# Eight spare U row buffers in the free weight slots, and U asked three groups ahead

### Which function is being tuned?

```python
def peer_ffn(h, wq, subkeys, u, v):           # u, v: 16384 rows of 1024 floats
    ...
    top, pos = lax.top_k(cand, PEER_TOPK)
    eidx = jnp.take_along_axis(cidx, pos, axis=-1)
    gate = jax.nn.softmax(top, axis=-1).astype(h.dtype)
    ...
    def block(args):                          # 128 tokens, 128 chosen experts each
        hk, ek, gk = args
        act = jax.nn.gelu(jnp.einsum('ted,td->te', u[ek], hk), approximate=False)
        return jnp.einsum('te,ted->td', gk * act, v[ek])
```

### What does the change do?

The two weight slots are cut into eight buffers of 4 KB a partition and added to the U buffers: 14 in layer 0, 16 in layer 1. They are used from the first group asked after the last product of the projection until 12 (layer 0) or 16 (layer 1) gathers before the end; before and behind, only a layer's own buffers serve. U is asked three groups ahead of the loop's counter in both layers. A buffer is chosen as the one used longest ago. SyncE asks for the next stage's first two weight tiles once the last dot product that reads a spare buffer is done. The V buffers and the order in which V is asked stay.

```diff
+    U_SPARE, V_SPARE = 8, 0
...
-ROW_RINGS = (Rings(6, 8, 0), Rings(8, 10, 1))
+ROW_RINGS = (Rings(6, 8, 3), Rings(8, 10, 3))
+
+class RowBuffers:
+    def __init__(self, signals, own, spare, count, first, last):
+        self.base = [sig.at(0) for sig in signals]
+        self.slot, self.before, self.round, used = [], [], [], [-1] * (own + spare)
+        for n in range(count):
+            wide = first <= n < last
+            s = min(range(own + spare if wide else own), key=lambda b: used[b])
+            self.slot.append(s)
+            self.before.append(used[s])
+            self.round.append(self.slot.count(s))
+            used[s] = n
+            signals[s].passed(16)
+        self.signals = signals
+        self.spare_until = max(used[own:], default=-1)
+
+    def landed(self, n):
+        s = self.slot[n]
+        return self.signals[s].sem, self.base[s] + 16 * self.round[n]
+
+    def groups_before(self, n):
+        return self.before[n] // GROUP + 1
...
+        count = self.total * GROUP
+        self.u = RowBuffers(m.u_in, rings.u, Rings.U_SPARE, count, (self.early + self.lead) * GROUP, count - 2 * rings.u)
+        self.v = RowBuffers(m.v_in, rings.v, Rings.V_SPARE, count, 0, count - rings.v)
...
     def ask_u(self, pool, g):
...
-        needed = max(self.u_dots_needed(g * GROUP + r) for r in range(GROUP))
+        needed = max(self.u.groups_before(g * GROUP + r) for r in range(GROUP))
         if needed:
             pool.wait_ge(m.dots_done.sem, self.at(m.dots_done, needed))
...
     def ask_v(self, pool, v):
         m = self.m
-        if v * GROUP >= self.v_slots:
-            pool.wait_ge(m.v_weighed.sem, self.at(m.v_weighed, v - self.v_slots // GROUP + 1))
+        needed = max(self.v.groups_before(v * GROUP + r) for r in range(GROUP))
+        if needed:
+            pool.wait_ge(m.v_weighed.sem, self.at(m.v_weighed, needed))
...
+    def sync(self, sp):
+
+        m = self.m
+        m.load(sp, m.used)
+        sp.wait_ge(m.dots_done.sem, self.at(m.dots_done, self.u.spare_until // GROUP + 1))
+        m.load(sp, m.used + RING)
...
+        spare = [m.ring[:, n * D // TILE_W, n * D % TILE_W:n * D % TILE_W + D] for n in range(Rings.U_SPARE + Rings.V_SPARE)]
+        UROWS += spare[:Rings.U_SPARE]
+        VROWS += spare[Rings.U_SPARE:]
...
             @block.sync
             def _(sp):
-                m.load(sp, m.used + RING)
+                experts.sync(sp)
```

More of the change, by code:

```diff
@@ L1780 @@
 class Rings:
+    U_SPARE, V_SPARE = 8, 0
     def __init__(self, u, v, lead):
         self.u, self.v, self.lead = u, v, lead
-ROW_RINGS = (Rings(6, 8, 0), Rings(8, 10, 1))
+ROW_RINGS = (Rings(6, 8, 3), Rings(8, 10, 3))
[18 more added lines that the diff above has]
+        return self.before[n] // GROUP + 1
 class Experts:
     def __init__(self, m, A, n_t, c0, HR, HID, IDX, GATE, keys, UROWS, VROWS, Y, DIAG, plan, last_product, rings):
-        self.u_slots, self.v_slots, self.lead = rings.u, rings.v, rings.lead
+        self.v_slots, self.lead = rings.v + Rings.V_SPARE, rings.lead
         self.m, self.A, self.n_t, self.c0 = m, A, n_t, c0
@@ L1861, in ask_u @@
             n = g * GROUP + r
-            pool.indirect_dma_start(self.UROWS[self.u_slot(n)][:, :], None, m.dram["u"],
-                                    bass.IndirectOffsetOnAxis(ap=self.IDX[:, n:n + 1], axis=0)).then_inc(m.u_in[self.u_slot(n)].sem, 16)
+            pool.indirect_dma_start(self.UROWS[self.u.slot[n]][:, :], None, m.dram["u"],
+                                    bass.IndirectOffsetOnAxis(ap=self.IDX[:, n:n + 1], axis=0)).then_inc(m.u_in[self.u.slot[n]].sem, 16)
     def ask_v(self, pool, v):
         m = self.m
-        if v * GROUP >= self.v_slots:
-            pool.wait_ge(m.v_weighed.sem, self.at(m.v_weighed, v - self.v_slots // GROUP + 1))
+        needed = max(self.v.groups_before(v * GROUP + r) for r in range(GROUP))
+        if needed:
+            pool.wait_ge(m.v_weighed.sem, self.at(m.v_weighed, needed))
             pool.sem_inc(m.rows_asked.sem, 1)
@@ L1871, in ask_v @@
             n = v * GROUP + r
-            pool.indirect_dma_start(self.VROWS[n % self.v_slots][:, :], None, m.dram["v"],
-                                    bass.IndirectOffsetOnAxis(ap=self.IDX[:, n:n + 1], axis=0)).then_inc(m.v_in[n % self.v_slots].sem, 16)
+            pool.indirect_dma_start(self.VROWS[self.v.slot[n]][:, :], None, m.dram["v"],
+                                    bass.IndirectOffsetOnAxis(ap=self.IDX[:, n:n + 1], axis=0)).then_inc(m.v_in[self.v.slot[n]].sem, 16)
+    def sync(self, sp):
[3 more added lines that the diff above has]
+        m.load(sp, m.used + RING)
     def gpsimd(self, pool):
@@ L1897, in dots @@
             n = g * GROUP + r
-            rows = self.UROWS[self.u_slot(n)]
-            dve.wait_ge(*self.u_landed(n))
+            rows = self.UROWS[self.u.slot[n]]
+            dve.wait_ge(*self.u.landed(n))
             dve.tensor_tensor_reduce(rows[:, :], rows[:, :], self.rows(), 1.0, 0.0, ALU.mult, ALU.add,
@@ L2023, in weigh @@
         for r in range(GROUP):
-            pe.wait_ge(*self.v_landed(g * GROUP + r))
-            rows = self.VROWS[(g * GROUP + r) % self.v_slots]
+            pe.wait_ge(*self.v.landed(g * GROUP + r))
+            rows = self.VROWS[self.v.slot[g * GROUP + r]]
             for half in range(2):
@@ L3409, in program @@
         A.tmp8 = m.sb(early, "tmp", [P, 24])
-        m.u_in = [Signal(m, f"u_in_{b}") for b in range(max(r.u for r in ROW_RINGS))]
-        m.v_in = [Signal(m, f"v_in_{b}") for b in range(max(r.v for r in ROW_RINGS))]
+        m.u_in = [Signal(m, f"u_in_{b}") for b in range(max(r.u for r in ROW_RINGS) + Rings.U_SPARE)]
+        m.v_in = [Signal(m, f"v_in_{b}") for b in range(max(r.v for r in ROW_RINGS) + Rings.V_SPARE)]
         m.cond_clear = Signal(m, "cond_clear")
```

### Where does the old version spend its time?

How to read it: one execution, slowest core, us unless ns; L and a number is a source line. 1 busy time by engine, 2 the same in 40 slices (tenths; PEclk the granted TensorE clock), 3 DMA queues, 4 the chain that set the end, 5 groups by cost and what they waited for, 6 DMA issues and landing times. The chain is left out here.

```text
span 3824.1 us, 41336 instructions
## 1 busy us (share of the span) xinstructions
PE 3195.6 (84%) x13252; PEld 2055.9 (54%) x13252; DVE 2486.3 (65%) x5350; ACT 1366.1 (36%) x2928; POOL 1649.8 (43%) x1731
## 2 busy tenths in 40 slices
PE   6988988777777777777988777777799999999999
PEld 4866743333233333333767322332278888889788
DVE  4266566677667677664475767776477577675675
ACT  3255321122221212212564211221165565555664
POOL 0010357777777777775120677777600120000300
PEclk8999989999999999999999999999999999999999
DMA  5243399999999999997263999999945335555244
GB/s 208 90 175 144 110 359 418 419 419 413 413 412 416 410 412 408 415 413 319 95 239 118 394 417 418 415 417 418 376 150 195 138 131 179 187 186 194 89 178 153
DMA packets 247029, 1095.76 MB, mean 287 GB/s; under 512 B 27296, under 2 KB 30752, under 8 KB 227616
## 3 DMA queue, kind: packets, MB, share of 16 engines
q0 software_dynamic: 221184, 805.40, 52.1%
q1 hardware_dynamic: 25632, 287.73, 20.5%
HBM read 1091.98 MB, written 1.05 MB: 286 GB/s over the span
## 5 line engine op out<-in xcount | busy, mean ns | idle before, releaser
L2027 PE MATMUL ps<-v_rows,diagonal 128*128 128x512 f32 x3072 | 1447.0, 618 | 458.6 <-ACT diagonal L1955 265.7
L1900 DVE CUSTOM_DVE_ANT_0 u_rows<-u_rows,ps 128x1024 f32<-128x1024 f32 x768 | 935.9, 1221 | 566.5 <-DMA u_rows<-in_u,experts 550.0
L2027 PEld LDWEIGHTS ps<-v_rows,diagonal 128*128 128x128 f32 x3072 | 571.3, 195 | 1313.5 <-issue 813.6
L1862 POOL DMA_INDIRECT u_rows<-in_u,experts x768 | 729.4, 950 | 342.2 <-issue 232.4
L1872 POOL DMA_INDIRECT v_rows<-in_v,experts x768 | 728.1, 948 | 247.4 <-issue 214.9
L1946 ACT ACTIVATE hidden<-hidden 128x2 f32<-128x2 f32 x384 | 77.5, 203 | 1522.9 <-DVEq L1902 1522.8
L2775 PE MATMUL ps<-h_high_low,weights_high 128*128 128x512 f32 x1408 | 497.3, 399 | 5.9 <-DVE h_high_low L2630 5.9
L3198 DVE TENSOR_TENSOR weights_low<-ring,weights_high 128x1024 fp32r<-128x1024 f32 (+1 forms) x328 | 403.2, 1241 | 2.7 <-ACT weights_high L3191 2.5
L2776 PE MATMUL ps<-h_high_low,weights_low 128*128 128x256 f32 x1408 | 393.9, 280 | 0.0
L3191 ACT ACTIVATE weights_high<-ring 128x1024 fp32r<-128x1024 f32 (+1 forms) x328 | 338.8, 1033 | 100.7 <-PE ps L2776 57.6
L2775 PEld LDWEIGHTS ps<-h_high_low,weights_high 128*128 128x128 f32 x1408 | 265.1, 188 | 72.2 <-DVE h_high_low L2630 5.7
(11 more groups left out here) (350 smaller groups left out, 4058.1 us busy)
## 6 DMA issues: line engine op xcount, KB each, us to landing
ring<-in_ffn_gu SPq DMA_DIRECT2D x44, 2048.0 KB, 8.2
ring<-in_w_in SPq DMA_DIRECT2D x26, 2048.0 KB, 8.2
ring<-in_w_mod SPq DMA_DIRECT2D x24, 2048.0 KB, 9.2
ring<-in_ffn_down SPq DMA_DIRECT2D x32, 1408.0 KB, 6.1
ring<-in_peer_wq SPq DMA_DIRECT2D x8, 2048.0 KB, 8.2
u_rows<-in_u,experts POOLq DMA_INDIRECT x768, 9.8
v_rows<-in_v,experts POOLq DMA_INDIRECT x768, 9.9
ring<-in_w_out SPq DMA_DIRECT2D x4, 2048.0 KB, 9.6
```

The costliest lines, as they stand in the source:

```text
L1862: pool.indirect_dma_start(self.UROWS[self.u_slot(n)][:, :], None, m.dram["u"], bass.IndirectOffsetOnAxis(ap=self.IDX[:, n:n + 1], axis=0)) ...
L1900: dve.tensor_tensor_reduce(rows[:, :], rows[:, :], self.rows(), 1.0, 0.0, ALU.mult, ALU.add, self.HID[:, t % 2, s + r:s + r + 1])
L2027: mm = pe.matmul(self.A.ps[:, self.Y_BANK + half, :], self.DIAG[:, (g % DIAGONALS) * GROUP + r, :], rows[:, half * 512:(half + 1) * 512], ...
```

### How long did it take before?

| what | value |
| --- | --- |
| median time | 3825.15 us |
| time of the profiled execution | 3826.09 us |
| its span | 3824.1 us |
| mean granted TensorE clock | 0.97 |
| TensorE matmuls busy | 3195.6 us, 84% |
| VectorE busy | 2486.3 us, 65% |
| ScalarE busy | 1366.1 us, 36% |
| GpSimd busy | 1649.8 us, 43% |
| queue of the indirect gathers | 221184 packets, 805.40 MB, 52.1% of 16 engines' span |
| queue of the other loads | 25632 packets, 287.73 MB, 20.5% |

### What did the forecast say?

The prediction took both gather loops to be bound by the DMA transfers, about 419 GB/s. It summed 9 us from the first loop's dips and 8 us from the starts to 17 us, giving 3808 us, range 3793 to 3826.

### What happened to the run time?

The edit cost 0.64% of the run time.

The kernel after takes 3847.88 us (median of ten, 3841.18 to 3851.42) against 3822.31 us before, measured beside it (ten, 3818.18 to 3830.09): a ratio of 1.0064, 95% interval 1.0055 to 1.0074, some 25 us slower. The profiled execution took 3850.27 us, its span is 3848.5 us.

What follows compares the result with a forecast made beforehand.

Steps and rivals of the forecast that it cites:

- Three more groups of U before the projection is done, 8 us: Start of both loops: U groups asked before the last projection ends (two more in the second) gain 8 of possible 12.5 us.
- The weight prefetch is paid either way: Both loops: the 4 MB weight prefetch, 10 us of queue, moves from loop start to end at no extra cost.
- the way to the slower side that the prediction named: Late prefetch competes with last gathers, next stage waits, twice 10 us, dips unchanged: about 3837 us; slower by over 0.3%: 0.09.
- The dips of the first loop, 9 us: First loop: transfers fall short of 419 GB/s by 13.7 us in all; U three groups ahead gains 9 us.
- TensorE's wait for diagonals: First loop: TensorE waits for the diagonals, made from the dot products; read as a sign of late U rows.
- the shortfall of the twelve slices: First loop: twelve slices of 95.6 us fall short of 419 GB/s by 60 GB/s in all, 13.7 us.
- the coupling of V rows to late U rows: First loop: landed V rows wait for late U rows, V buffers free late, GpSimd stops; U three groups ahead removes this.

### Why was the prediction wrong?

The prediction was 17 us faster, 3808 us; it came out some 25 us slower, outside the range and on the other side.

**What the main cause is.** The keys, the indices of the rows to fetch, are made by VectorE in sets of 16 groups. With the lead, GpSimd asks U groups 0 to 16 of the first layer before any V row, and group 16, the seventeenth, is the first that needs the second set. GpSimd stood 12.1 us there, the V requests behind it, and V was asked 23.0 us after the projection's last product instead of 1.8 us. With that one group asked behind the first V groups the kernel took 14.7 us less (3833.15 against 3847.88 us), and the wait fell to 2.1 us; 11.3 of those 14.7 us are seen in the first loop's trace, from its first U request to its last V product (1336.5 against 1347.8 us). This is more than half of the loss.

**"Three more groups of U before the projection is done, 8 us": this step failed.** It took the idle time of the queue at the start as time that more requests would fill, less what they wait for their buffers. It left out the other wait of the same request, the one for keys, which stands in the function shown; counting 14 + 3 against 16 groups a set would have found it. That wait cost the 14.7 us just named, where 8 us were to be gained. Without it there was no gain in the first loop either: its early requests use the same six U buffers, each of which waits for its dot product, and with the seventeenth group moved V was still asked 8.7 us after the projection's last product. With all three groups of the lead asked behind the first V groups, the keys came later still, GpSimd stood 14.8 us before the seventeenth group, and the first loop took 1348.3 us.

In the second loop, where no second set of keys is needed so early, the step was right in kind. Before the change GpSimd stood 6.5 us there until the projection was done, after it not at all. With the lead behind V it stood 5.6 us again, and that loop took 676.5 us instead of 671.1 us.

**"The weight prefetch is paid either way": wrong, the second cause.** Before, 3.65 of its 4.19 MB moved before the first V request of the first loop and 3.31 MB before that of the second, while the projection still ran. Inside the loop the queue is full and GpSimd issues at the same pace as it, so little is made up. The late prefetch alone, with all buffers and leads as before, made the kernel 0.30% slower (0.18 to 0.43%), about 12 us of the 20 us that the bytes take of the queue. In the trace of that kernel the first loop is 5.6 us longer (1338.3 against 1332.7) and the second 6.2 us (673.0 against 666.8). Of the way to the slower side that the prediction named, the first half came true, the prefetch competing with the last gathers; the second did not, the next stage waiting for its first tile: its first product started 14.1 us after the last V product in the kernel after and 14.2 us before.

**"The dips of the first loop, 9 us": the sign was read rightly, the gain in time is not shown.** TensorE's wait for diagonals went from 245.0 to 2.3 us, as forecast, and the shortfall of the twelve slices from 13.7 us to 6.0 us, so 7.7 us for the 9. But the wait only changed its name: TensorE stood 270.6 us before and 298.7 us after, now for V rows. With spares and late prefetch but the lead of before, the wait for diagonals stayed at 249.4 us, and the kernel took 3830.84 us; with the lead and the seventeenth group moved the wait was 4.3 us and the time 3833.15 us. So the coupling of V rows to late U rows, which the prediction held to be what the dips come from, was nearly gone and no time came of it, at least none that outweighed that V was asked only 8.7 us after the projection's last product. The later half of the loop kept its dips, and their cause stays open.

**What is left over.** The late prefetch cost 12.3 us, spares and lead together gave back 3.0 us, which is within the intervals of zero, and the wait for keys cost 14.7 us. That these make 24.0 us is no test of them, since each is the difference to the next kernel in the row; it is 1.6 us short of the 25.6 us measured because the kernel before had a median of 3822.31 us in one set of runs and 3823.94 us in the other. The traces say where the time lies: the first loop is 15.1 us longer after (1347.8 against 1332.7), the second 4.3 us (671.1 against 666.8), and the stage between them 5.3 us (310.5 against 305.2 us from the last V product to the first U request). That stage took 306.9 to 313.2 us in the traces of the five experiments, whose code is the same there, always more than before. The first U request, up to which the code is the same in all seven traces, comes anywhere from 458.4 to 469.5 us, so 5.3 us may be the scatter of single traces; whether they are, or come from the change, stays open.

### What carries over to other kernels?

When requests of one engine are moved ahead, list every wait of the moved request, not only the one for a buffer, and count where it crosses the next batch of what it depends on; an engine that asks in order holds back all that stands behind. Memory that looks empty may be the place of a transfer that runs in idle time; taking it moves those bytes, and in a loop bound by the queue much of their time is lost, here some 12 of 20 us. Before filling an idle queue with more requests, find what keeps it idle: in the first loop it was the buffers' release and not the number of requests; in the second GpSimd stood with buffers free until the projection was done, and there more requests did fill it. A wait that a change takes away proves nothing as long as the engine then waits as long for something else.

### What did the runs show of the hardware?

GpSimd needs 0.94 us and 0.30 us between for an indirect gather of 512 KB, 1.24 us, and the queue 1.25 us at 419 GB/s: the two are balanced to about 1%, so a stop of GpSimd that lets the queue run dry is hardly made up in a loop of 1300 us. With a stop of 2.1 us instead of 12.1 us the first loop was 11.3 us shorter. Weight loads of another engine's queue are served beside the gathers, not behind them: in the 16 us after their request 4.18 MB of them took 61.2% of the engines, and the gathers 39.9%.
